# Loading adaLN's scale tiles first and running twelve first convolution tiles on scaled x

## The chip, the cores and the metric

The kernel runs on all eight cores of one Trainium2 chip. The metric is the device time of the slowest core in microseconds. Each core has TensorE (matrix products), VectorE and ScalarE (elementwise work), GpSimd, and SyncE, whose queue here issues the loads of the weights from memory into the core's own memory, the arena. Every engine works through its own list of instructions in order and waits on counters (semaphores) that other engines or transfers raise.

## The reference

Two blocks follow each other on 256 tokens of width 2048. Only the start of the first block is touched here. It is, cut to what matters:

```python
c_act = jax.nn.silu(c)
mod = c_act @ w_ada[l] + b_ada[l]                  # 2048 -> 3 * 2048
shift, scale, gate = jnp.split(mod, 3, axis=-1)
h = rms_norm(x, norm1_w[l]) * (1.0 + scale[:, None, :]) + shift[:, None, :]
proj = h @ w_in[l] + b_in[l]
(q, k, v, o, z_a, i_pre, f_pre, u, b_gate, c_gate, z_b, g_a, g_b) = jnp.split(proj, split_points, axis=-1)
h_b = b_gate * causal_depthwise_conv(c_gate * u, conv_w[l])
y_b = (h_b * jax.nn.silu(z_b)) @ w_proj_b[l]
merged = jax.nn.sigmoid(g_a) * y_a + jax.nn.sigmoid(g_b) * y_b
x = x + gate[:, None, :] * (merged @ w_out[l])
```

The row `mod` holds shift, scale and gate, 16 columns of 128 each. Everything that follows needs h, which needs scale and shift.

## The kernel before, in words

All weights are cut into tiles of 2048 x 128 numbers, 1 MB each, listed in one order by `tile_list` (L66); TILES has a name, a chunk and a kind for each. SyncE loads the tiles in that order into RAW = 5 slots in turn: the load of tile n waits until TensorE is done with the tile that had the slot before (L424 to L432). In the stretch that the change touches there are four kinds of tile:

- "full": ScalarE rounds the tile into one of HI = 3 buffers (`w_hi`, L878), VectorE subtracts to get the rest (`w_lo`, L1304), and TensorE makes 3 x 16 products with 256 tokens (L490 to L492). ScalarE then takes the result out of one of BANKS = 4 banks (`take`, L887).
- "one": the same rounding and subtraction, but TensorE multiplies with the one vector `c_act` (L496, L497, L499). The row that comes out goes through ScalarE (`take_rows`, L891), back through TensorE (`fold`, L526) and through ScalarE again into a column of `mod` (L899).
- "plain": TensorE reads the unrounded tile (L487); no rounding, no subtraction.
- "summed": VectorE multiplies the tile by `c_act` (L1299) and sums it over its 16 parts (L1300); TensorE needs only one small product (L533).

Both `prepare` functions run ahead: in step n they do the rounding, the subtraction or the sum of tile n + 2, and for that they wait until TensorE is done with tile n - 1.

The program starts with the 32 tiles of shift and scale, a shift tile and a scale tile by turns (FIRST_ADA), the first "one" and the second "plain". During these VectorE adds the squares of x (L1363), TensorE adds them over the partitions (L563), ScalarE takes the root (L985) and VectorE normalizes x (L1366, L1367). When four columns of scale and shift are there, `first_h` on ScalarE (L970) and `rest_of_h` on VectorE (L1336, L1339) make a quarter of h. This is called the loading stage here.

Then comes the convolution stage: for each of 16 groups j the four full tiles u, c, b and zb, and for the first 12 groups also one summed tile of gate (the tiles ada 32 to 43). VectorE mixes u and c through the convolution (L1396 to L1400), and multiplies by b and zb (L1409 to L1314). After group 0 TensorE computes the rows of the two small gates, and after group 1 VectorE works through a block of twelve small instructions for them (`first_gates`, L1378 to L1389). Then comes the gb/pb loop, in which a tile gb and a tile pb alternate 16 times, and the rest of the program.

## Time and profile before

| | |
|---|---|
| median of 3 runs | 2118.98 us (2118.46 to 2121.64) |
| profiled execution, its own time | 2120.72 us |
| its span, slowest core (core 4) | 2119.0 us |
| TensorE busy | 1830.4 us (86%) |
| VectorE busy | 1335.9 us (63%) |
| ScalarE busy | 918.2 us (43%) |
| loading stage | about 0 to 134 us |
| convolution stage | about 134 to 522 us |
| gb/pb loop | about 522 to 706 us |

In the rows, PE is TensorE, DVE is VectorE, ACT is ScalarE, POOL is GpSimd and SPq is SyncE's queue. L304 is line 304 of the kernel. "x18" is a number of instructions. A bracket behind an instruction is the idle time of its engine in front of it and what ended it. The granted clock is a share of TensorE's full 2.4 GHz. All rows are of core 4.

### The profile page before, as it was taken

To read this page: it belongs to the slowest core of one execution; us is meant where nothing else is said; L and a number is where in the kernel's file an instruction comes from. 1 tells how busy PE (TensorE), PEld (TensorE's weight loads), DVE (VectorE), ACT (ScalarE), POOL (GpSimd) and SP (SyncE) were. 2 spreads that over 40 slices of the span, in tenths; PEclk is the share of its full clock that TensorE was granted. 3 is DMA by queue.
4 is the path that set the end of the run, shared out by engine and by line. 5 is a ranking of instruction groups with operands and counts; after the bars stand their busy time and mean duration, and the time that the engine had idled before them with its cause. 6 is when DMAs were issued, how large, how long until landed. Compare 5 with 4: busy or idle time off the path is not lost.

```text
span 2119.0 us, 35619 instructions; the slowest of 8 cores (2104.2 to 2119.0 us)
## 1 busy us (share of the span) xinstructions
PE 1830.4 (86%) x15824; PEld 1775.8 (84%) x15824; DVE 1335.9 (63%) x1352; ACT 918.2 (43%) x1109; POOL 115.3 (5%) x113
## 2 busy tenths in 40 slices
PE   6999999999999999999999999979999978883000
PEld 4789999999999999999999999968898868872000
DVE  3667778855444455555556676567565676768777
ACT  4444443444333444555554434555656463641000
POOL 3000000000000000000000000000000000016430
PEclk9999999999999999999999999999999998897555
DMA  9975676655555444444444657533344366799997
GB/s 301 300 246 189 220 238 229 219 199 180 186 189 182 176 163 160 160 167 171 159 165 179 228 201 244 182 120 139 128 152 160 110 208 201 238 310 328 334 343 243
DMA packets 60458, 436.65 MB, mean 206 GB/s; under 512 B 6896, under 2 KB 7536, under 8 KB 7664
## 3 DMA queue, kind: packets, MB, share of 16 engines
q1 hardware_dynamic: 50208, 364.53, 49.4%
q0 software_dynamic: 9216, 67.11, 9.4%
q10 hardware_dynamic: 880, 2.71, 0.4%
q8 instruction: 125, 2.05, 0.4%
q14 instruction: 29, 0.24, 0.0%
HBM read 434.07 MB, written 0.26 MB: 205 GB/s over the span
## 4 chain that ended last, share of the span: by engine, by line
PE 72%; DMA 11%; DVE 9%; ACT 4%; issue 2%; POOL 1%; SPq 0%; DVEq 0%; POOLq 0%; ACTq 0%
PE bank L490 21%; PE bank L492 20%; PE bank L491 20%; DMA arena<-in_peer_v,arena 5%; DVE w_lo L1304 3%; DMA arena<-in_peer_u,arena 2%; ACT w_hi L878 2%; DMA arena<-in_w_ada 2%; PE bank L497 1%; POOL arena L1944 1%; PE bank L496 1%; PE bank L487 1%; PE bank L751 1%; DMA arena<-in_w_in 1%; DMA arena<-in_w_query 1%
## 5 line engine op out<-in xcount | busy, mean ns | idle before, releaser
L1304 DVE TENSOR_TENSOR w_lo<-arena,w_hi 128x2048 fp32r<-128x2048 f32 x304 | 694.1, 2290 | 480.1 <-ACT w_hi L878 475.6
L490 PE MATMUL bank<-h_hi,w_hi 128*128 128x256 f32 x3008 | 866.0, 288 | 20.4 <-DVE w_lo L1304 9.3
L492 PE MATMUL bank<-h_hi,w_lo 128*128 128x256 f32 x3008 | 854.8, 284 | 0.0
L491 PE MATMUL bank<-h_lo,w_hi 128*128 128x256 f32 x3008 | 854.8, 284 | 0.0
L490 PEld LDWEIGHTS bank<-h_hi,w_hi 128*128 128x128 f32 x3008 | 581.1, 193 | 27.2 <-issue 17.8
L878 ACT ACTIVATE w_hi<-arena 128x2048 fp32r<-128x2048 f32 x304 | 579.6, 1907 | 49.7 <-DMA arena<-in_w_ada 27.0
L491 PEld LDWEIGHTS bank<-h_lo,w_hi 128*128 128x128 f32 x3008 | 581.1, 193 | 0.3
L492 PEld LDWEIGHTS bank<-h_hi,w_lo 128*128 128x128 f32 x3008 | 580.7, 193 | 0.0
L887 ACT ACTIVATE arena<-bank,par 128x256 f32<-128x256 f32 x144 | 68.4, 475 | 390.6 <-PE bank L492 390.4
L854 PE MATMUL bank<-arena,same_token 128*32 128x512 f32 x8 | 5.3, 821 | 180.0 <-DVE arena L1855 180.0
L854 PEld LDWEIGHTS bank<-arena,same_token 128*32 128x32 f32 x8 | 1.1, 144 | 183.6 <-issue 182.2
L490 PE MATMUL bank<-branch_hi,w_hi 128*128 128x256 f32 x512 | 144.9, 283 | 0.0
L491 PE MATMUL bank<-branch_lo,w_hi 128*128 128x256 f32 x512 | 144.9, 283 | 0.0
L492 PE MATMUL bank<-branch_hi,w_lo 128*128 128x256 f32 x512 | 144.9, 283 | 0.0
L497 PE MATMUL bank<-w_hi,own_parts 128*72 128x128 f32 (+1 forms) x832 | 120.2, 235 | 18.0 <-DVE w_lo L1304 8.9
L497 PEld LDWEIGHTS bank<-w_hi,own_parts 128*72 128x72 f32 (+1 forms) x832 | 110.4, 146 | 22.1 <-issue 9.9
L496 PE MATMUL bank<-w_lo,own_parts 128*36 128x128 f32 (+1 forms) x780 | 109.6, 232 | 0.0
L1918 POOL TENSOR_TENSOR arena<-arena,masks 128x256 f32<-128x256 f32 x16 | 11.6, 736 | 1687.2 <-ACT arena L1052 1063.6
L490 PEld LDWEIGHTS bank<-branch_hi,w_hi 128*128 128x128 f32 x512 | 98.3, 192 | 0.0
L491 PEld LDWEIGHTS bank<-branch_lo,w_hi 128*128 128x128 f32 x512 | 98.3, 192 | 0.0
L492 PEld LDWEIGHTS bank<-branch_hi,w_lo 128*128 128x128 f32 x512 | 98.3, 192 | 0.0
L496 PEld LDWEIGHTS bank<-w_lo,own_parts 128*36 128x36 f32 (+1 forms) x780 | 91.3, 117 | 0.2
(370 smaller groups left out, 2269.2 us busy)
## 6 DMA issues: line engine op xcount, KB each, us to landing
arena<-in_w_in SPq DMA_DIRECT2D x216, 1024.0 KB, 5.7
arena<-in_w_ada SPq DMA_DIRECT2D x48, 1024.0 KB, 8.9
arena<-in_w_out SPq DMA_DIRECT2D x32, 1024.0 KB, 6.7
arena<-in_w_pb SPq DMA_DIRECT2D x16, 1024.0 KB, 5.5
arena<-in_w_pa SPq DMA_DIRECT2D x16, 1024.0 KB, 6.0
arena<-in_w_query SPq DMA_DIRECT2D x16, 1024.0 KB, 17.6
arena<-in_x ACTq DMA_DIRECT2D x1, 2048.0 KB, 17.7
arena<-in_x SPq DMA_DIRECT2D x1, 2048.0 KB, 15.0
```

The source lines that it names most:

```text
L487: ins = mm(bank[0:m, 0:P], operand[:, k, :], raw[s][:, k, :], start=first, stop=last)
L490: mm(bank[:, 0:T], wh, hi[:, k, :], start=first, stop=False)
L491: mm(bank[:, 0:T], wh, lo[:, k, :], start=False, stop=False)
L492: ins = mm(bank[:, 0:T], wl, hi[:, k, :], start=False, stop=last)
L496: mm(bank[0:m // 2, 0:P], operand[:, k, 0:m // 2], wl, start=False, stop=False)
L497: ins = mm(bank[0:m, 0:P], operand[:, k, :], wh, start=first, stop=last)
L751: ins = mm(banks[4 + 2 * n][:, c * P:(c + 1) * P], dC[:, 2 * n + c, :], dD[:, 4 * n + c, :], start=True, stop=True)
L878: fn(w_hi[m % HI][:, :, :], raw[SLOT[m]], ACT.Copy).then_inc(rounded, 1)
L887: fn(dst, ended(tag, i)[:, 0:T], func, **kw).then_inc(tile_evac, 1)
L1304: v.tensor_tensor(w_lo[s][:, :, :], raw[s], w_hi[m % HI][:, :, :].bitcast(F32), ALU.subtract).then_inc(split, 1)
L1918: return nc.gpsimd.tensor_tensor(view, view, b3(causal_mask, 2), ALU.mult)
L1944: nc.gpsimd.indirect_dma_start(gathered[b], None, table, bass.IndirectOffsetOnAxis(ap=idx[:, i:i + 1], axis=0)).then_inc(g_landed[b], 16)
```

## The change

The scale tiles are loaded first, all 16 of them, twelve as "one" and four as "plain". From them alone x can be normalized and scaled; that product is split into `scaled_hi` and `scaled_lo`. The 16 shift tiles follow, ten as "one" and six as "summed", and twelve full tiles (u, c, b and zb of groups 0, 1 and 2) stand between them. These twelve run on scaled x without the shift, and their results are kept aside (`kept`). The list of the first 44 tiles thus reads, by their number: 0 to 15 scale; 16, 17 shift; 18 u 0; 19 shift; 20 c 0; 21, 22 shift; 23 b 0; and so on to 40 shift; 41 c 2; 42 b 2; 43 zb 2.

What the twelve results lack is shift times their weights. So each of the twelve weight tiles is loaded a second time as a summed tile "fix", one per group in groups 3 to 14 of the convolution stage; VectorE multiplies it by the shift columns and sums it, and the sum enters as a bias when ScalarE copies the kept result (`take_kept`). The convolution of groups 0, 1 and 2 is done after groups 6, 10 and 14. The twelve summed gate tiles, which had that place, go into the gb/pb loop, one per round in its first twelve rounds. VectorE's sum of the squares (L1363) is gone; TensorE makes 16 products of the squares with ones in its place, after tile 6, and ScalarE takes the root after tile 7.

The diff, cut to its core:

```diff
-H_PARTS = [19, 21, 27]
-FIRST_ADA = [i for k in range(KT) for i in (k, KT + k)]
+AHEAD = 3
+CONV_TAGS = ("u", "c", "b", "zb")
+SHIFTS_BEFORE = [2, 1, 2, 1, 2, 2, 1, 2, 1, 2, 0, 0]
...
-    for n, i in enumerate(FIRST_ADA):
-        add("ada", i, "ada", i, "plain" if n % 2 else "one")
-    for j in range(KT):
-        for tag in ("u", "c", "b", "zb"):
+    for k in range(KT):
+        add("ada", KT + k, "ada", KT + k, "plain" if k % 4 == 3 else "one")
+    shift = 0
+    for e, n in enumerate(SHIFTS_BEFORE):
+        for m in range(n):
+            add("ada", shift, "ada", shift, "summed" if m else "one")
+            shift += 1
+        tag, j = CONV_TAGS[e % 4], e // 4
+        add(tag, j, "in", IN1[tag] + j, "full")
+    for j in range(AHEAD, KT):
+        for tag in CONV_TAGS:
             add(tag, j, "in", IN1[tag] + j, "full")
-        if j < KT - LATE_ADA:
-            add("ada", 32 + j, "ada", 32 + j, "summed")
+        e = j - AHEAD
+        if e < 4 * AHEAD:
+            add("fix", e, "in", IN1[CONV_TAGS[e % 4]] + e // 4, "summed")
...
+            if branch == "pb" and j - 1 < KT - LATE_ADA:
+                add("ada", 31 + j, "ada", 31 + j, "summed")
...
+                if n == 6:
+                    for k in range(KT):
+                        if k % 8 == 0:
+                            pe.wait_ge(squares, k // 8 + 1)
+                        ins = mm(banks[4][:, 0:T], ones[:, :], x_squares[:, k, :], start=k == 0, stop=k == KT - 1)
+                    ins.then_inc(ss_ready, 1)
...
+            def first_scaled(q):
+
+                act.wait_ge(mod_ready, q + 1)
+                act.wait_ge(xr_ready, q + 1)
+                for k in range(4 * q, 4 * q + 4):
+                    ins = fn(scaled_hi[:, k, :], x_first[:, k, :], ACT.Copy, scale=w1s[:, k:k + 1])
+                ins.then_inc(h_rounded, 1)
...
+            for n in range(FIRST):
+                tag, i = TILES[n][:2]
+                if n in (10, 12, 14, 17):
+                    first_scaled((10, 12, 14, 17).index(n))
+                for q in range(4):
+                    if n == NO["ada", 4 * q + 3] + 2:
+                        first_h(q)
+                if SUMMED[n]:
+                    take_summed(i)
+                elif tag == "ada":
+                    slot(tag, i)
+                    take_rows(tag, i, 1 if PLAIN[n] else 2)
+                else:
+                    slot(tag, i)
+                    take(tag, i, kept[:, 4 * i + CONV_TAGS.index(tag), :])
...
+            def take_kept(j):
+
+                act.wait_ge(tile_evac, NO["fix", 4 * j + 3] + 1)
+                for m, (tag, dst, func) in enumerate(CONV):
+                    buffer_free(tag, j)
+                    fn(dst, kept[:, 4 * j + m, :], func, bias=kept_bias[:, 4 * j + m:4 * j + m + 1]).then_inc(kept_in, 1)
...
+                        by = mod[:, 0:KT] if TILES[m][0] == "fix" else cact[:, :]
+                        link(v.tensor_tensor(raw[s], raw[s], by.unsqueeze(2).broadcast_to([P, KT, P]), ALU.mult))
...
+            def rest_of_scaled(q):
+
+                dve.wait_ge(mod_ready, q + 1)
+                dve.wait_ge(h_rounded, q + 1)
+                for k in range(4 * q, 4 * q + 4):
+                    ins = v.scalar_tensor_tensor(out=scaled_lo[:, k, :], in0=x_first[:, k, :], scalar=w1s[:, k:k + 1],
+                                                 in1=scaled_hi[:, k, :].bitcast(F32), op0=ALU.mult, op1=ALU.subtract)
+                ins.then_inc(h_split, 1)
```

Three places in the engines' lists show the change. The first is ScalarE in the loading stage, around the root of the mean square (the second `ACT_TABLE_LOAD`, with the table that the root needs). In the kernel before:

```order
L899 ACTIVATE mod<-bank,par 128x1
L891 ACTIVATE rows<-bank 1x128
L878 ACTIVATE w_hi_60<-arena 128x2048
L899 ACTIVATE mod<-bank,par 128x1
L891 ACTIVATE rows<-bank 2x128
L985 ACT_TABLE_LOAD
L985 ACTIVATE arena<-bank,eps_col 128x256
L899 ACTIVATE mod<-bank,par 128x1
L891 ACTIVATE rows<-bank 1x128
L878 ACTIVATE w_hi_59<-arena 128x2048
```

And now, where the `rows` in front of the table load is that of tile 7 and the `w_hi` behind the root is that of tile 10:

```order
L906 ACTIVATE w_hi_58<-arena 128x2048
L927 ACTIVATE mod<-bank,par 128x1
L919 ACTIVATE rows<-bank 1x128
L1034 ACT_TABLE_LOAD
L1034 ACTIVATE arena<-bank,eps_col 128x256
L906 ACTIVATE w_hi_59<-arena 128x2048
L927 ACTIVATE mod<-bank,par 128x1
L919 ACTIVATE rows<-bank 2x128
L927 ACTIVATE mod<-bank,par 128x1
L919 ACTIVATE rows<-bank 2x128
L994 ACTIVATE scaled_hi<-arena,w1s 128x256 x4
L906 ACTIVATE w_hi_58<-arena 128x2048
```

The root has moved from tile 12 of 32 to behind tile 7, and the row of that tile, the rounding of tile 10 and the four parts of scaled x stand around it in one line.

The second is VectorE among the shift tiles. In the kernel before, a piece in the middle of the loading stage (`w_lo` is the subtraction of a tile, 128x256 x4 and the row behind it a quarter of h):

```order
L1304 TENSOR_TENSOR w_lo_51<-arena,w_hi_59 128x2048
L1325 SCALAR_TENSOR_TENSOR w1s<-mod,par 128x4
L1336 TENSOR_SCALAR arena<-arena,w1s,mod 128x256 x4
L1339 TENSOR_TENSOR h_lo<-arena,h_hi 128x1024
L1304 TENSOR_TENSOR w_lo_53<-arena,w_hi_58 128x2048
L1336 TENSOR_SCALAR arena<-arena,w1s,mod 128x256 x4
L1339 TENSOR_TENSOR h_lo<-arena,h_hi 128x1024
L1304 TENSOR_TENSOR w_lo_50<-arena,w_hi_60 128x2048
```

And now, from tile 28 to tile 33 (the pair L1359, L1360 is the sum of a shift tile):

```order
L1364 TENSOR_TENSOR w_lo_52<-arena,w_hi_59 128x2048
L1364 TENSOR_TENSOR w_lo_53<-arena,w_hi_60 128x2048
L1359 TENSOR_TENSOR arena<-arena,cact 128x2048
L1360 TENSOR_REDUCE arena<-arena 128x128
L1364 TENSOR_TENSOR w_lo_50<-arena,w_hi_59 128x2048
L1408 TENSOR_SCALAR arena<-arena,w1s,mod 128x256 x4
L1411 TENSOR_TENSOR h_lo<-arena,h_hi 128x1024
L1364 TENSOR_TENSOR w_lo_51<-arena,w_hi_60 128x2048
L1364 TENSOR_TENSOR w_lo_52<-arena,w_hi_58 128x2048
```

Where every second tile was plain and needed nothing of VectorE, each tile now needs a subtraction or a sum.

The third is VectorE in the gb/pb loop. Before, two rounds (L1432 is the product of the gate and the branch):

```order
L1304 TENSOR_TENSOR w_lo_52<-arena,w_hi_60 128x2048
L1304 TENSOR_TENSOR w_lo_53<-arena,w_hi_58 128x2048
L1432 TENSOR_TENSOR arena<-arena 128x256
L1304 TENSOR_TENSOR w_lo_49<-arena,w_hi_59 128x2048
L1304 TENSOR_TENSOR w_lo_50<-arena,w_hi_60 128x2048
L1432 TENSOR_TENSOR arena<-arena 128x256
```

And now two of the first twelve rounds, each beginning with the subtraction of a pb tile:

```order
L1364 TENSOR_TENSOR w_lo_52<-arena,w_hi_60 128x2048
L1359 TENSOR_TENSOR arena<-arena,cact 128x2048
L1360 TENSOR_REDUCE arena<-arena 128x128
L1364 TENSOR_TENSOR w_lo_49<-arena,w_hi_59 128x2048
L1518 TENSOR_TENSOR arena<-arena 128x256
L1364 TENSOR_TENSOR w_lo_50<-arena,w_hi_60 128x2048
L1359 TENSOR_TENSOR arena<-arena,cact 128x2048
L1360 TENSOR_REDUCE arena<-arena 128x128
L1364 TENSOR_TENSOR w_lo_52<-arena,w_hi_59 128x2048
L1518 TENSOR_TENSOR arena<-arena 128x256
```

The sum of a gate tile now stands between the subtraction for pb and that for the next gb.

## Rows read from the trace of the kernel before

**Rows 1.** The page's first part: busy time, share of the span, instructions.
```profile
PE 1830.4 (86%) x15824; PEld 1775.8 (84%) x15824; DVE 1335.9 (63%) x1352; ACT 918.2 (43%) x1109; POOL 115.3 (5%) x113
```

**Rows 2.** Busy time by stage: loading, first convolution tiles, the gb/pb loop.
```profile
core 4: us, PE busy (x) PEld busy (x) DVE busy (x) ACT busy (x) POOL busy (x), PEclk, DMA share, GB/s
0.00:134.00 134.00, 109.15 (x1117) 88.43 (x1118) 66.14 (x51) 61.82 (x108) 17.97 (x33) 0.99 0.95 307
134.00:214.00 80.00, 74.48 (x606) 72.59 (x605) 60.62 (x58) 32.19 (x33) 0.00 (x0) 0.98 0.50 178
522.00:706.00 184.00, 184.00 (x1536) 184.00 (x1535) 80.17 (x48) 71.34 (x64) 0.00 (x0) 1.00 0.52 183
```

**Rows 3.** Groups by form, 0 to 135 us: busy us, mean ns.
```profile
L1304 DVE TENSOR_TENSOR w_lo<-arena,w_hi 128x2048 fp32r<-128x2048 f32 x18 | 41.2, 2291 | 56.8 <-ACT w_hi L878 56.8
L878 ACT ACTIVATE w_hi<-arena 128x2048 fp32r<-128x2048 f32 x19 | 36.2, 1906 | 29.7 <-DMA arena<-in_w_ada 27.0 <-DMA arena<-in_w_in 2.7
...
L970 ACT ACTIVATE h_hi<-arena,mod,w1s 128x256 fp32r<-128x256 f32 x16 | 8.3, 588 | 1.4 <-DVE w1s L1325 1.4
...
L1363 DVE TENSOR_REDUCE arena<-arena 128x256 f32<-128x4096 f32 x1 | 7.2, 7211 | 0.0
...
L1367 DVE TENSOR_TENSOR arena<-arena 128x4096 f32<-128x4096 f32 x1 | 4.4, 4424 | 0.0
...
L1336 DVE TENSOR_SCALAR arena<-arena,w1s,mod 128x256 f32<-128x256 f32 x12 | 4.1, 410 | 0.0
...
L1339 DVE TENSOR_TENSOR h_lo<-arena,h_hi 128x1024 fp32r<-128x1024 f32 x3 | 3.7, 1225 | 0.1
...
L1366 DVE RECIPROCAL arena<-arena 128x256 f32<-128x256 f32 x1 | 1.7, 1746 | 0.0
```

**Rows 4.** Instructions in time, ScalarE, loading stage: start us, duration us.
```profile
50.42 1.91 ACT L878 ACTIVATE w_hi<-arena 128x2048 fp32r<-128x2048 f32 x1 [0.76 <-DMA arena<-in_w_ada]
...
56.99 1.92 ACT L878 ACTIVATE w_hi<-arena 128x2048 fp32r<-128x2048 f32 x1 [1.73 <-DMA arena<-in_w_ada]
...
68.26 1.28 ACT L985 ACT_TABLE_LOAD   x1
69.56 0.47 ACT L985 ACTIVATE arena<-bank,eps_col 128x256 f32<-128x256 f32 x1
```

**Rows 5.** Instructions in time, TensorE, one split and one plain tile.
```profile
27.97 0.23 PE L497 MATMUL bank<-w_hi,cact_parts 128*2 128x128 f32 x1 [1.79 <-DVE w_lo L1304]
...
29.98 0.38 PE L526 MATMUL bank<-ones,rows 1*128 1x1 f32 x2
30.29 3.65 PE L487 MATMUL bank<-arena,cact 128*1 128x128 f32 x32
```

**Rows 6.** Instructions in time, VectorE, convolution stage: one weight tile summed.
```profile
147.19 1.01 DVE L1400 SCALAR_TENSOR_TENSOR arena<-arena,par 128x256 f32<-128x256 f32 x2
148.11 2.28 DVE L1299 TENSOR_TENSOR arena<-arena,cact 128x2048 f32<-128x2048 f32 x1
150.43 3.88 DVE L1300 TENSOR_REDUCE arena<-arena 128x128 f32<-128x2048 f32 x1
154.24 2.28 DVE L1304 TENSOR_TENSOR w_lo<-arena,w_hi 128x2048 fp32r<-128x2048 f32 x1
```

**Rows 7.** Instructions in time, ScalarE: first and twelfth convolution tile taken.
```profile
139.61 0.47 ACT L887 ACTIVATE arena<-bank,par 128x256 f32<-128x256 f32 x1 [3.18 <-PE bank L492]
...
214.21 0.48 ACT L887 ACTIVATE arena<-bank,par 128x256 f32<-128x256 f32 x1 [2.12 <-PE bank L492]
```

**Rows 8.** Busy time by 2 us around VectorE's gate block (columns as above).
```profile
198.00:200.00 2.00, 0.00 (x0) 0.00 (x0) 2.00 (x2) 0.21 (x1) 0.00 (x0) 1.00 0.12 49
...
202.00:204.00 2.00, 2.00 (x11) 2.00 (x11) 1.89 (x5) 0.00 (x0) 0.00 (x0) 0.50 0.53 127
```

**Rows 9.** Instructions in time, ScalarE, the gb/pb loop: two tiles taken.
```profile
533.60 0.38 ACT L887 ACTIVATE arena<-bank 128x256 f32<-128x256 f32 x1 [3.49 <-PE bank L492]
...
539.36 0.47 ACT L887 ACTIVATE arena<-bank,par 128x256 f32<-128x256 f32 x1 [3.58 <-PE bank L492]
```

181 lines of the change are left out of this document (102 added, 79 removed).

## The prediction

> **What bounds the kernel now.** I read the busy times first: TensorE has 1830.4 of 2119.0 us, so outside the loading stage what counts is whether TensorE ever stops [rows 1]. The busy times by stage say where it is not the bound: from 0 to 134 us the transfer engines are 95% busy at 307 GB/s and VectorE has only 66 of 134 us, so the loads set the pace; in the gb/pb loop TensorE is busy for all of 184 us, VectorE for 80 [rows 2]. In the loading stage two tiles land 56.99 - 50.42 = 6.57 us apart, 3.28 us a tile [rows 4]. A full tile takes 539.36 - 533.60 = 5.76 us of TensorE [rows 9]. So TensorE's work in the loading stage is worth little, and twelve full tiles, 12 x 5.76 = 69 us, could stand there for 12 x 3.28 = 39 us of loads. With nothing else in the way the change is good for about that difference, some 30 us. The question is whether the loads still set the pace.
>
> **What VectorE has to do.** A subtraction is 2.29 us alone, 2.25 in a row of work [rows 3]; a summed tile takes 154.24 - 148.11 = 6.13 us [rows 6]. Before, of 32 tiles 16 were plain and cost VectorE nothing. Now, of the 28 tiles 16 to 43, ten are "one", twelve full and six summed: 22 x 2.25 + 6 x 6.13 = 86.3 us. To this come the quarters of h, each 4 x 0.345 + 1.23 = 2.6 us [rows 3], 10.5 for four, and the rests of scaled x, which the trace does not show. Its operation stands in the convolution, two of 256 columns in 1.01 us with a wait between [rows 6], so four cost at most 2.0; the subtraction of the same 1024 numbers costs 1.23 [rows 3]. I take 1.75, nearer to the first, 7 for four. Together about 104 us in a stretch in which the loads need 28 x 3.28 = 92. VectorE becomes the bound.
>
> **The stage, step by step** (tiles by their number in the list). Up to tile 6 little differs; its products end near 47.5 us, an estimate from its landing at 50.42 - 4 x 3.28 = 37.3 [rows 4], ScalarE's two halves of the squares and VectorE's block of small instructions (within 2).
>
> 1. TensorE makes the 16 products of the squares. A plain tile is 16 products of 128 columns in 3.65 us [rows 5]; with 256 columns that is 7.3. Then plain tile 7, 3.65, and its fold, 0.38: 58.8. VectorE's own sum of 7.2 us is gone [rows 3], but it only delayed VectorE; this one stands in TensorE's list, and ScalarE waits for tile 7 with the rounding of tile 10 behind it in its list. Two small steps, 0.5, the table load and the root, 1.28 + 0.47 [rows 4], the rounding, 1.91, VectorE's 2.29: 65.3. VectorE has idled some 11 us.
> 2. To the weights of tile 18, the first full one: reciprocal 1.75, normalizing 4.42 [rows 3], five subtractions 11.2, three rests of scaled x 5.3, one summed tile 6.13: 28.8. ScalarE makes four parts of scaled x in 2.06 (8.3 for 16) [rows 3], then rounds, 1.91; twice VectorE waits for that pair, 5 us together: 99.
> 3. The fourth quarter of scaled x comes only now: 2.06 on ScalarE, 1.75 on VectorE, 103. Tile 18 ends near 105.
> 4. VectorE up to tile 43: 20 subtractions 45.0, five summed 30.7, three quarters of h 7.9: 83.6, to 187. Where ScalarE does a quarter of h between two roundings, or holds a rounding until TensorE has given a buffer back, VectorE waits 1 to 2 us; carried through list by list I count 7 in all: 194. With no wait at all 187, with twice as many 201.
> 5. TensorE has tile 41 from 189.5 (its weights are ready two subtractions before the last); 41, 42, 43 take 17.3: the twelfth convolution tile ends at 207.
> 6. TensorE now stands still repeatedly, 2 to 5 us before tiles 18, 23, 28, 31 and 41. Before, the stretch 198 to 200 without work was followed by a granted clock of 0.50, the 1.2 GHz level, from 202 to 204 [rows 8]. At that level 3.5 us of work lose about half. Four such falls, about half of it on the path: 3 us. The twelfth tile ends at 210.
>
> The Trainium skill ("TensorE: Matmul & The Clock Gate", section "Why this matters for your kernels") advises against gaps between bursts of matmuls since the clock then falls back. The row at 202 us agrees, and the step above is priced by it alone.
>
> In the kernel before, the twelfth convolution tile is taken at 214.2 [rows 7]. But it has done more by then: from the first tile's start at 139.61 - 5.76 = 133.9, twelve tiles make 203.0; the other 11.2 us are the small gates' rows, two summed tiles and the stop at VectorE's block. After the change these come in groups 3 and 4, at the same price. So this stage gives (210 + 11.2) - 214.2 = +7 us. It is even at 203, and the whole change, with the two terms below, at 194.
>
> A rule would make it less. The Trainium skill ("VectorE: DVE Perf Modes", section "The perf-mode tier table") has the reduction run at the basic rate only, as the fp32 tensor-tensor does, and its rules for authors advise against it on a hot path. At that rate the reduction would be some 2.3 us, an estimate from that page, and a summed tile 4.5. Six of them would save 10 us here and the waits of the loop below, and the time would come out near 2119. The row has 3.88 us for the reduction beside 2.28 for the product of as many numbers [rows 6], so the measurement decides, and I give this no chance.
>
> **The convolution stage after that.** TensorE had no stop there after 214 us. The groups have the same tiles as before, with "fix" where the gate tile was: nothing. Three times the convolution of a kept group is added, some 4 us of VectorE in a round of 23.3 us that has 19.5; two subtractions must be ready 11.5 us later and come about 1 us early. I put 1 us in all (0 to 6).
>
> **The gb/pb loop.** Twelve summed tiles come in. Each costs TensorE 0.2, 2.6 together, if VectorE keeps up: its round is 2 x 2.25 + 6.13 + 0.43 = 11.1 of 11.7 us. But the list has three tiles a round and three buffers, so the rounding of a pb tile has to wait until the pb tile before is done. From that end: ScalarE's take 0.3 and rounding 1.9, VectorE's subtraction 2.3, the summed tile 6.1, the subtraction for the next gb tile but one 2.3: 12.9. Then this gb tile and its pb tile, 11.5: two rounds in 24.4 us, 12.2 each, against 11.52 now. 12 x 0.68 = +8 us (2.6 if it hides, 18 if each round loses 1.5).
>
> **Sum.** +7 + 1 + 8 = +16 us on the profiled execution's own 2120.7, which is 1.7 above the median of the runs: 2136.7 there, 2135 against the median of 2119.
>
> **The rivals.**
> - *VectorE runs through* (the other side). If ScalarE's roundings were always ready, VectorE's list from 43 us on (30 subtractions 67.5, six summed 36.8, and 24 for the rest) would end at 171; the last two full tiles bring the twelfth end to 183. Then (183 - 203) + 9 = -11: 2108; at the pace of the loads alone (tile 43 lands at 37 + 37 x 3.28 = 158, its product ends 10 later) near 2093. For it: VectorE idled 57 us of the first 135 [rows 3], there is room to move. Against: ScalarE is one list, with the row of tile 7, the root and the quarters in front of roundings. It decides once the twelfth tile ends before 194.
> - *Even.* The waits are half of mine (end at 200) and the loop's are hidden (2.6): 0.6, with 1 for the kept groups: 2119.6.
> - *Both engines late.* The clock falls at every stop and TensorE's lateness is passed on to ScalarE's roundings by the three buffers: the end at 220, the loop loses 1.3 a round: 17 + 2 + 16 = 35: 2154. For it: the row at 0.50; against: from 134 to 214 us TensorE stood still for 5.5 of 80 us at a mean clock of 0.98 [rows 2].
>
> **How the numbers follow.** My forecast 0.58 (2126 to 2146), VectorE running through 0.17, even 0.14, both late 0.11. The range leaves out the best part of the first rival and the worst of the last: 2108 to 2150. A measurement of this kernel can tell 0.2%, 4.2 us, from no change. The forecast and the last rival are slower, 0.69, and a little of the even case makes 0.72; faster 0.17; the rest, 0.11, within.
>
> **What would show it.** In the profile after: VectorE over 90% busy from about 85 to 195 us and the transfer share well below 0.95 there; the table load of the root behind a stop of ScalarE near 59 us; the first full tile taken near 105, the twelfth near 210 (by 194 I am wrong about the sign); several stretches at 0.50; in the gb/pb loop rounds of 12.2 us with TensorE waiting for the subtraction at every second gb tile, and VectorE over 90% busy. Wrong in the loop alone would be rounds of 11.75. If TensorE stops in the convolution stage at groups 6, 10 and 14, the kept groups cost more than I said.

## The result and the profile after

The changed kernel is slower: 1.0116 of the time before, 95% interval 1.0097 to 1.0135, where both were timed on one chip (medians 2144.1 and 2119.6 us). In the first comparison, of fewer runs, the ratio was 1.011 (1.0062 to 1.0159); its profiled execution took 2145.63 us. Runs in which the cores of a die had a lower clock throughout are left out of all these numbers, and so are cores 0 and 1 of the kernel before with its gate sums in gb/pb, whose granted clock was 0.81 from 110 to 270 us. The prediction was 2135 (2108 to 2150), ratio 1.0075: the side was right, the size 9 us short.

The cores' spans go from 2134.6 to 2143.8 us, the slowest is core 2. All rows of after are of that core. The first part of the page (busy time, share of the span, instructions) answers to [rows 1]:

```profile
PE 1829.3 (85%) x15686; PEld 1784.5 (83%) x15686; DVE 1455.0 (68%) x1412; ACT 936.7 (44%) x1147; POOL 144.3 (7%) x113
```

TensorE is busy as long as before (1830.4), VectorE 119 us longer, and the span has grown by 25: what was added shows as TensorE standing still or, as the next rows show, working at a lower clock. The busy times by stage, with the gb/pb loop in the third row, answer to [rows 2]:

```profile
0.00:134.00 134.00, 96.05 (x898) 87.51 (x899) 81.13 (x67) 63.84 (x94) 17.71 (x33) 0.89 0.79 254
134.00:214.00 80.00, 69.12 (x608) 67.74 (x607) 63.11 (x38) 38.55 (x52) 0.00 (x0) 0.91 0.74 241
546.00:724.00 178.00, 170.92 (x1421) 170.59 (x1421) 140.40 (x67) 68.45 (x72) 0.00 (x0) 1.00 0.67 243
```

Two things are to be seen. In the loading stage the transfers no longer set the pace (they are busy for 0.79 of the time at 254 GB/s, before 0.95 and 307), and the granted clock is 0.89 and 0.91, where it was 0.99 and 0.98. In the loop TensorE stands still for 7.1 of 178 us, where it never stood still.

Where the time was lost is read from three moments in each kernel, each a mean over the eight cores of the profiled execution: the taking of the twelfth convolution tile, the end of the convolution stage (the last group is mixed), and the gb/pb loop from its first product of gate and branch (L1432, in after L1518) to its last.

| | before | after | after, second profile |
|---|---|---|---|
| root of the mean square | 68.3 | 61.1 | 61.5 |
| first convolution tile taken | 138.1 | 106.7 | 107.2 |
| twelfth taken | 212.9 | 213.9 | 214.4 |
| convolution stage ends | 516.9 | 530.2 | 530.7 |
| gb/pb loop, its length | 167.1 | 177.7 | 177.7 |
| last product of ga and pa | 1294.9 | 1318.8 | 1319.3 |
| mean span | 2113.0 | 2138.8 | 2137.7 |

The convolution stage ends 13.3 us late, the loop adds 10.6, together 23.9, and 23.9 is the lateness 600 us further on (1318.8 - 1294.9). Up to there nothing else matters; the 1 to 2 us that the mean span has on top of it come later, and their cause stays open.

**The root.** Instructions in time (start, duration, in a bracket the idle time before and what ended it), first TensorE's, then ScalarE's, the last one VectorE's. They answer to the plain tile in [rows 5] and the root in [rows 4]:

```profile
47.25 8.00 PE L589 MATMUL bank<-arena,ones 128*128 128x256 f32 x32
55.19 3.65 PE L504 MATMUL bank<-arena,cact 128*1 128x128 f32 x32
...
59.19 0.26 ACT L927 ACTIVATE mod<-bank,par 128x1 f32<-128x1 f32 x1 [9.62 <-PE bank L543]
...
60.91 0.47 ACT L1034 ACTIVATE arena<-bank,eps_col 128x256 f32<-128x256 f32 x1
61.28 1.90 ACT L906 ACTIVATE w_hi<-arena 128x2048 fp32r<-128x2048 f32 x1
...
63.21 2.29 DVE L1364 TENSOR_TENSOR w_lo<-arena,w_hi 128x2048 fp32r<-128x2048 f32 x1 [11.32 <-ACT w_hi L906]
```

TensorE's 16 products of the squares and the plain tile stand between ScalarE and the next rounding; ScalarE idles 9.62 us and VectorE 11.32.

**The loading stage.** TensorE's stops from 94 to 200 us that last over half a microsecond (two more pairs, at 138 and 173 us, are left out; they read like the second):

```profile
97.06 0.56 PE L550 MATMUL bank<-ones,arena 128*128 128x1 f32 x2 [5.02 <-DVE arena L1360]
99.22 0.55 PE L507 MATMUL bank<-scaled_hi,w_hi 128*128 128x256 f32 x1 [1.09 <-issue]
117.84 0.35 PE L550 MATMUL bank<-ones,arena 128*128 128x1 f32 x2 [0.69 <-DVE arena L1360]
120.04 0.35 PE L507 MATMUL bank<-scaled_hi,w_hi 128*128 128x256 f32 x1 [1.54 <-DVE w_lo L1364]
...
152.28 0.38 PE L543 MATMUL bank<-ones,rows 2*128 2x1 f32 x2 [2.30 <-ACT rows L919]
154.54 0.35 PE L507 MATMUL bank<-scaled_hi,w_hi 128*128 128x256 f32 x1 [1.89 <-DVE w_lo L1364]
...
193.13 0.35 PE L550 MATMUL bank<-ones,arena 128*128 128x1 f32 x2 [0.69 <-DVE arena L1360]
195.33 0.35 PE L507 MATMUL bank<-scaled_hi,w_hi 128*128 128x256 f32 x1 [1.54 <-DVE w_lo L1364]
```

They come in six pairs. First comes a wait for the sum of a shift tile or for a row (0.69 us in four of them, 5.02 in the first, 2.30 in the fourth), then the small products that follow, then a wait of 1.09 to 1.89 us in front of a full tile, for its weights where the profile names what ended it. Together they last 19.2 us. What follows a pair is in the busy times by microsecond, around the second one (the third column from the end is the granted clock):

```profile
117.00:118.00 1.00, 0.31 (x5) 0.19 (x2) 1.00 (x2) 1.00 (x3) 0.00 (x0) 1.00 0.84 287
...
119.00:120.00 1.00, 0.00 (x0) 0.00 (x0) 1.00 (x2) 1.00 (x4) 0.00 (x0) 1.00 0.86 287
...
121.00:122.00 1.00, 1.00 (x6) 1.00 (x6) 1.00 (x1) 1.00 (x3) 0.00 (x0) 0.50 0.90 336
122.00:123.00 1.00, 1.00 (x7) 1.00 (x6) 0.10 (x1) 1.00 (x1) 0.00 (x0) 0.50 1.07 410
123.00:124.00 1.00, 1.00 (x7) 1.00 (x6) 0.45 (x1) 0.51 (x1) 0.00 (x0) 0.50 0.97 352
124.00:125.00 1.00, 1.00 (x10) 1.00 (x10) 1.00 (x1) 0.00 (x0) 0.00 (x0) 0.97 1.06 328
```

At 0.50, which is 1.2 GHz, TensorE makes 6 or 7 products in a microsecond, and 10 behind it. Every core has six such falls, the last of them beginning between 193 and 199 us. Counted in slices of half a microsecond from 90 to 196 us and averaged over the cores, 21.7 us are spent at 0.50; before, it was 1.3 us. At half the clock 21.7 us are at most 10.8 us of work not done.

The takes of the first and the twelfth convolution tile answer to [rows 7]:

```profile
107.16 0.38 ACT L915 ACTIVATE arena<-bank 128x256 f32<-128x256 f32 x1 [2.34 <-PE bank L509]
...
214.36 0.38 ACT L915 ACTIVATE arena<-bank 128x256 f32<-128x256 f32 x1 [3.57 <-PE bank L509]
```

**The gb/pb loop.** TensorE's waits from 560 to 706 us (in total, times, longest):

```profile
PE bank L507 <- DVE w_lo L1364: 5.9, 5, 1.2
```

Two rounds, ScalarE, then VectorE, then TensorE's stop; the takes of gb and pb answer to [rows 9]:

```profile
595.88 0.38 ACT L915 ACTIVATE arena<-bank 128x256 f32<-128x256 f32 x1 [3.48 <-PE bank L509]
596.16 1.91 ACT L906 ACTIVATE w_hi<-arena 128x2048 fp32r<-128x2048 f32 x1
...
620.70 0.38 ACT L915 ACTIVATE arena<-bank 128x256 f32<-128x256 f32 x1 [3.48 <-PE bank L509]
...
598.10 2.29 DVE L1364 TENSOR_TENSOR w_lo<-arena,w_hi 128x2048 fp32r<-128x2048 f32 x1 [1.38 <-ACT w_hi L906]
600.31 2.28 DVE L1359 TENSOR_TENSOR arena<-arena,cact 128x2048 f32<-128x2048 f32 x1
602.62 3.88 DVE L1360 TENSOR_REDUCE arena<-arena 128x128 f32<-128x2048 f32 x1
606.41 2.29 DVE L1364 TENSOR_TENSOR w_lo<-arena,w_hi 128x2048 fp32r<-128x2048 f32 x1
...
608.85 0.36 PE L507 MATMUL bank<-h_hi,w_hi 128*128 128x256 f32 x1 [1.20 <-DVE w_lo L1364]
```

From the take of a pb tile through the rounding, the subtraction, the summed tile and the next subtraction to TensorE's first product are 608.85 - 595.88 = 12.97 us, then two tiles and the small product: 620.70 - 595.88 = 24.82 us for two rounds.

### The profile page after: what moved, and what is told of

Read it like the earlier page. It is cut to its first block, busy times and chain, and to the rows that moved or that the text cites. A ratio compares the mean times of both kernels' runs of the same rounds, so it can differ in the third digit from the quotient of the medians.

```text
span 2143.8 us, 35493 instructions; the slowest of 8 cores (2134.6 to 2143.8 us)
## 1 busy us (share of the span) xinstructions
PE 1829.3 (85%) x15686; PEld 1784.5 (83%) x15686; DVE 1455.0 (68%) x1412; ACT 936.7 (44%) x1147; POOL 144.3 (7%) x113
## 4 chain that ended last, share of the span: by engine, by line
PE 68%; DVE 12%; DMA 8%; ACT 5%; issue 4%; POOL 3%; ACTq 0%; DVEq 0%; POOLq 0%
PE bank L507 19%; PE bank L509 19%; PE bank L508 19%; DMA arena<-in_peer_v,arena 5%; DVE w_lo L1364 3%; POOL arena L2030 3%; ACT w_hi L906 3%; DVE arena L1360 2%; PE bank L514 1%; DMA live_ones<-in_live_ones 1%; DVE arena L1359 1%; PE bank L513 1%; PE bank L779 1%; DMA arena<-in_peer_u,arena 1%; DMA arena<-in_w_query 1%
## 5 line engine op out<-in xcount | busy, mean ns | idle before, releaser
L1364 DVE TENSOR_TENSOR w_lo<-arena,w_hi 128x2048 fp32r<-128x2048 f32 x310 | 707.1, 2290 | 403.2 <-ACT w_hi L906 399.7
L507 PE MATMUL bank<-h_hi,w_hi 128*128 128x256 f32 x2816 | 813.3, 289 | 25.4 <-DVE w_lo L1364 16.3
L509 PE MATMUL bank<-h_hi,w_lo 128*128 128x256 f32 x2816 | 801.1, 284 | 0.0
L508 PE MATMUL bank<-h_lo,w_hi 128*128 128x256 f32 x2816 | 801.1, 284 | 0.0
L906 ACT ACTIVATE w_hi<-arena 128x2048 fp32r<-128x2048 f32 x310 | 590.7, 1906 | 23.4 <-DMA arena<-in_w_ada 12.7
L507 PEld LDWEIGHTS bank<-h_hi,w_hi 128*128 128x128 f32 x2816 | 544.9, 193 | 33.1 <-issue 18.6
L508 PEld LDWEIGHTS bank<-h_lo,w_hi 128*128 128x128 f32 x2816 | 545.1, 194 | 0.3
L509 PEld LDWEIGHTS bank<-h_hi,w_lo 128*128 128x128 f32 x2816 | 544.4, 193 | 0.0
L915 ACT ACTIVATE arena<-bank,par 128x256 f32<-128x256 f32 x132 | 62.7, 475 | 361.4 <-PE bank L509 358.5
L1360 DVE TENSOR_REDUCE arena<-arena 128x128 f32<-128x2048 f32 x34 | 131.2, 3858 | 1.2
```

Source lines behind the costliest of these rows:

```text
L507: mm(bank[:, 0:T], wh, hi[:, k, :], start=first, stop=False)
L508: mm(bank[:, 0:T], wh, lo[:, k, :], start=False, stop=False)
L509: ins = mm(bank[:, 0:T], wl, hi[:, k, :], start=False, stop=last)
L906: fn(w_hi[m % HI][:, :, :], raw[SLOT[m]], ACT.Copy).then_inc(rounded, 1)
L915: fn(dst, ended(tag, i)[:, 0:T], func, **kw).then_inc(tile_evac, 1)
L1360: v.tensor_reduce(w_sum[m % HI], raw[s].rearrange("p k c -> p c k"), AX.X, ALU.add).then_inc(split, 1)
```

## The experiments

There are twelve runs, each against the kernel before on the same chip; the last is the changed kernel itself, timed again. The chips differ: before took 2119.8 and 2119.6 us on one chip and 2114.0 on another, where four kernels ran (marked * in the table). So times are compared as ratios; moments of a marked kernel and an unmarked one differ by some 2 us for the chip alone. "From first to twelfth" is the stretch between the takes of the first and the twelfth convolution tile, and "at 0.50" the time at half the clock from 90 to 196 us; both are means over the cores. The rows shown are of core 2 of each kernel.

| kernel | ratio (95%) | from first to twelfth | twelfth | at 0.50 | loop |
|---|---|---|---|---|---|
| before | 1 | | 212.9 | 1.3 | 167.1 |
| after | 1.0116 (1.0097 to 1.0135) | 107.2 | 214.4 | 21.3 | 177.7 |
| gate sums apart | 1.0078 (1.0062 to 1.0094) | 107.1 | 213.3 | 22.2 | 169.1 |
| before, gate sums in gb/pb | 1.0036 (1.0009 to 1.0063) | | | | 177.7 |
| no summed shift tiles | 1.0064 (1.0050 to 1.0079) | 103.1 | 204.2 | 3.4 | 177.7 |
| squares summed by VectorE | 1.0112 (1.0096 to 1.0128) | 107.2 | 212.4 | 25.4 | 177.7 |
| root early * | 1.0095 (1.0079 to 1.0111) | 107.3 | 205.9 | 22.6 | 177.7 |
| TensorE kept busy * | 1.0101 (1.0076 to 1.0126) | 101.4 | 206.3 | 8.5 | 177.7 |
| halved sums | 1.0062 (1.0046 to 1.0078) | 107.1 | 212.5 | 23.9 | 171.0 |
| three remedies * | 1.0026 (1.0001 to 1.0051) | 102.7 | 196.1 | 2.6 | 169.1 |
| two groups ahead * | 1.0010 (0.9999 to 1.0021) | | | | 169.1 |
| all remedies, six halved sums | 1.0006 (0.9996 to 1.0017) | 101.4 | 200.9 | 9.6 | 169.1 |
| all remedies, three halved sums | 1.0002 (0.9974 to 1.0030) | 101.7 | 196.8 | 3.0 | 169.1 |

### The loop's chain of 24.4 us: gate sums apart, and gate sums in the kernel before

The first edit spreads the gate sums: eight in every second round of gb/pb, eight in every second round of ga/pa.

```diff
-LATE_ADA = 4
+LATE_ADA = 8
+LATE_AT = {2 * n: 3 * KT - LATE_ADA + n for n in range(LATE_ADA)}
+PB_AT = {2 * n: 2 * KT + n for n in range(KT - LATE_ADA)}
...
-            if branch == "pb" and j - 1 < KT - LATE_ADA:
-                add("ada", 31 + j, "ada", 31 + j, "summed")
+            if branch == "pb" and j - 1 in PB_AT:
+                add("ada", PB_AT[j - 1], "ada", PB_AT[j - 1], "summed")
...
```

> The changed kernel, with its twelve summed gate tiles no longer one in each of the first twelve gb/pb rounds: eight stand in every second gb/pb round, and the other four join the four that the ga/pa loop had, so that eight stand there in every second round. Theory (a chain over two rounds: the pb tile's end, ScalarE's rounding, VectorE's subtraction, sum and subtraction, two tiles of TensorE, 24.4 us for two rounds): with a round without a sum in between the chain has room, so from the first to the last product of gate and branch the gb/pb loop takes about 169 us instead of 177.6 in the changed kernel (167.1 before), the ga/pa loop 1 us more, and the whole about 8 us less than the changed kernel's 2144, near 2136. Rival (each summed tile costs its 0.9 us wherever it stands): nothing gained, 2144.

The second does this part of the change alone: the kernel before, with its twelve gate sums moved from the convolution groups to the first twelve gb/pb rounds.

```diff
-        if j < KT - LATE_ADA:
-            add("ada", 32 + j, "ada", 32 + j, "summed")
...
+            if branch == "pb" and j - 1 < KT - LATE_ADA:
+                add("ada", 31 + j, "ada", 31 + j, "summed")
...
```

> The kernel before, with one part of the change alone: its twelve summed gate tiles go from the convolution stage into the first twelve gb/pb rounds; loading stage and first tiles as before. Theory (the loop pays by its own chain): the convolution stage ends 2.6 us earlier, the gb/pb loop takes 177.6 us instead of 167.1, together +8 us, near 2127. Rival (the loop was late only since VectorE came into it behind): about 0, 2119.

With a sum in every second round the loop takes 169.1 us, TensorE has no stop in it that the trace shows, and the time is 8 us less than after's (1.0078 against 1.0116), as the theory said. In the kernel before, the move alone makes the loop 177.7 us, as long as in the changed kernel to a tenth. TensorE's waits from 560 to 700 us there answer to those shown of the changed kernel (5.9 us in five):

```profile
PE bank L490 <- DVE w_lo L1304: 5.7, 5, 1.2
```

The convolution stage, without its gate sums, ends 7.2 us earlier (510.3 against 517.5), where 2.6 were expected. Both are means of cores 2 to 7. Some 5 us of the 7.2 come before the twelfth convolution tile, where TensorE's stop behind VectorE's gate block falls from 2.99 to 0.91 us (core 4) and no stretch at 0.50 follows it. So the move by itself costs 10.6 - 7.2 = 3.4 us, and the whole time agrees (medians 2124.0 and 2119.8 us; by the ratio's interval 2 to 13 us). In the changed kernel the fix tiles stand where the gate sums stood, so nothing is given back.

So the loop's loss of 10.6 us belongs to one part of the change and needs nothing of the rest. With every second round free 2.0 us of it are left (169.1 - 167.1), for eight sums.

### Who holds the loading stage: no summed shift tiles

```diff
-            add("ada", shift, "ada", shift, "summed" if m else "one")
+            add("ada", shift, "ada", shift, "one")
```

> The changed kernel with the six summed shift tiles as tiles of kind one: VectorE has 6 x (6.1 - 2.25) = 23 us less among the first 44 tiles, ScalarE six roundings more (11 us), TensorE about 6 x 2 = 12 us more. Theory (VectorE's list is the bound of that stretch): the twelfth convolution tile, taken at 214.4 us in the changed kernel, is taken 7 to 15 us earlier, the whole near 2134. Rival (TensorE, slowed by its clock, is the bound): it is taken 5 to 12 us later, near 2153.

VectorE loses 6 x 3.84 us of work (6.13 - 2.29), TensorE gets some 2 us more for each of the six, and the twelfth tile comes 10.2 us earlier than in the second profile of after. Of these, 6.1 us are there at the first convolution tile already (101.1 against 107.2): the sum of tile 17, which TensorE waited 5.02 us for, is one of the six. The stretch from first to twelfth gives the other 4.1. Stops that are left (one at 93 us and two more of 0.61 us, at 134 and 187, are left out):

```profile
114.27 0.36 PE L507 MATMUL bank<-scaled_hi,w_hi 128*128 128x256 f32 x1 [0.61 <-DVE w_lo L1364]
...
144.34 0.38 PE L543 MATMUL bank<-ones,rows 2*128 2x1 f32 x2 [0.61 <-ACT rows L919]
146.60 0.36 PE L507 MATMUL bank<-scaled_hi,w_hi 128*128 128x256 f32 x1 [1.89 <-DVE w_lo L1364]
167.35 0.35 PE L507 MATMUL bank<-scaled_hi,w_hi 128*128 128x256 f32 x1 [0.61 <-DVE w_lo L1364]
```

The single stops of 0.61 us leave the clock alone; the one pair, at 144 and 147 us, is followed by the one fall that is left (3.4 us at 0.50). TensorE is now 95% busy from 100 to 200 us, and the transfers are near their old share again (0.94 from 100 to 150 us). This run alone does not tell whether VectorE's work or the falls had been the price, since both went together. The next three do.

### The root: squares summed by VectorE, and the root early

The first gives VectorE's single sum of the squares back, in step 5 of its list, and lets TensorE make one product of it in front of tile 7:

```diff
                 if n == 6:
-                    for k in range(KT):
...
-                        ins = mm(banks[4][:, 0:T], ones[:, :], x_squares[:, k, :], start=k == 0, stop=k == KT - 1)
-                    ins.then_inc(ss_ready, 1)
+                    pe.wait_ge(summed, 1)
+                    mm(banks[4][:, 0:T], ones[:, :], start_sum, start=True, stop=True).then_inc(ss_ready, 1)
...
+                if n == 5:
+                    dve.wait_ge(squares, 2)
+                    v.tensor_reduce(start_sum, x_squares.rearrange("p k t -> p t k"), AX.X, ALU.add).then_inc(summed, 1)
```

> The changed kernel with one part undone: VectorE sums the squares again (7.2 us, now behind tile 6, where it stood idle), TensorE makes one product instead of 16. Theory (TensorE's 7.3 us of products hold ScalarE, and so VectorE idles 11 us before the rounding of tile 10): the root comes 5 to 7 us earlier, the twelfth convolution tile 4 to 6 us earlier, near 2139. Rival (the 7.2 us only go back into VectorE's full list): no gain, 2144 or up to 2149.

It moved the root by 1.7 us at most (59.8), where 5 to 7 were expected; other kernels with the same code up to there have it between 60.2 and 61.5. VectorE, TensorE and ScalarE in time show why:

```profile
42.60 7.19 DVE L1418 TENSOR_REDUCE arena<-arena 128x256 f32<-128x4096 f32 x1
...
49.85 1.22 PE L588 MATMUL bank<-arena,ones 128*128 128x256 f32 x2 [3.00 <-DVE arena L1418]
...
57.04 0.26 ACT L925 ACTIVATE mod<-bank,par 128x1 f32<-128x1 f32 x1 [7.94 <-PE bank L544]
```

TensorE stands still for VectorE's sum, with the plain tile 7 queued behind, and ScalarE's list has the row of tile 7 in front of the root. The product was in the wrong place: the wait simply changed its name. The second edit puts the product behind tile 7. Against the first:

```diff
-                if n == 6:
+                if n == 7:
                     pe.wait_ge(summed, 1)
...
```

> The changed kernel with the squares summed by VectorE behind tile 6 and the one product of TensorE behind plain tile 7, not in front of it as in squares_dve, where TensorE stood still for the sum and then made tile 7 at the 1.2 GHz level. Theory (the late root is what VectorE idles for, some 10 us): the root ends near 53 us instead of 61.4, the first full tile is taken near 100 instead of 107, the twelfth near 207 instead of 214, the whole near 2137. Rival (behind it VectorE's list is full and takes the gain back): root early, but the twelfth tile not more than 2 us earlier, 2142.

Now the root is taken at 52.6, the first convolution tile at 98.6 and the twelfth at 205.9, all three 8.5 to 9 us earlier than in the second profile of after; from first to twelfth nothing changes (107.3). The chip of this run was the quicker one, and the next run, on the same chip and with after's code up to the root, tells its share: its root is at 59.4 and its first tile at 104.9. So the edit is worth 6.8 us at the root and some 6 at the first tile, and the other 2 us are the chip's. The time gains 4.5 us (1.0095 against 1.0116), with an uncertainty of about as much.

### The clock alone: TensorE kept busy

Eight small products of ones with ones, written to a bank that nothing reads, are put in front of TensorE's wait for each of the six summed shift tiles. They do no useful work.

```diff
+                if n < FIRST:
+                    for _ in range(8):
+                        mm(banks[5][:, 0:P], ones[:, :], ones[:, :], start=True, stop=True)
                 pe.wait_ge(tile_evac, n - BANKS + 1)
                 pe.wait_ge(split, SPLIT_NO[n] + 1)
```

> The changed kernel with eight added products of ones (128 columns, about 1.8 us, results unused) on TensorE in front of the wait for each of the six summed shift tiles, where TensorE stood still for 7.8 us in all and the granted clock fell. Theory (the falls to 1.2 GHz hold TensorE back, and it holds the roundings back): the clock stays at 1.00 in most of 110 to 200 us and the twelfth tile is taken 3 to 5 us earlier, near 2140. Rival (VectorE's list alone sets the pace): clock at 1.00, same time, 2144; if the products come in the way, up to 2149.

The time at 0.50 falls from 21.3 to 8.5 us and the stretch from first to twelfth from 107.2 to 101.4, with VectorE's work unchanged. The chip doesn't explain it, since root early, on the same chip, has 107.3. The busy times from 100 to 200 us, first of the second profile of after, then of this kernel:

```profile
100.00:150.00 50.00, 45.55 (x406) 44.68 (x407) 42.39 (x24) 24.45 (x37) 0.00 (x0) 0.89 0.71 233
150.00:200.00 50.00, 41.35 (x366) 40.38 (x363) 41.28 (x25) 26.32 (x35) 0.00 (x0) 0.90 0.77 259
```

```profile
100.00:150.00 50.00, 46.19 (x455) 45.52 (x455) 44.26 (x26) 27.69 (x40) 0.00 (x0) 0.98 0.76 255
150.00:200.00 50.00, 48.59 (x461) 48.09 (x460) 39.80 (x22) 24.47 (x34) 0.00 (x0) 0.98 0.71 251
```

VectorE's waits between the take of the first tile and the weights of the twelfth fall too, from 14.7 to 10.6 us in the mean of the cores: 4 us had been passed on to it. So some 6 us of the stage are the clock's. In the whole time the interval is too wide to show as much (1.0101 against 1.0116), because one of the five runs took 2144.7 us; the other four lie between 2130.9 and 2134.2, and by its median the kernel has 1.0087, 6 us less than after. The moments of the stage show it without that doubt.

### The length of the sums alone: halved sums

```diff
-                        v.tensor_reduce(w_sum[m % HI], raw[s].rearrange("p k c -> p c k"), AX.X, ALU.add).then_inc(split, 1)
+                        for k in (8, 4, 2):
+                            link(v.tensor_tensor(raw[s][:, 0:k, :], raw[s][:, 0:k, :], raw[s][:, k:2 * k, :], ALU.add))
+                        v.tensor_tensor(w_sum[m % HI], raw[s][:, 0, :], raw[s][:, 1, :], ALU.add).then_inc(split, 1)
```

> The changed kernel with one edit: the sum over the 16 parts of a summed tile is not one reduction (3.88 us) but four additions that each halve the tile (1024, 512, 256, 128 numbers; from the row of 1.23 us for 1024 numbers some 1.25 + 0.65 + 0.35 + 0.2 = 2.45 us). A summed tile then takes 4.7 us of VectorE and not 6.13. Theory (the length of the sums is what TensorE waits for): six sums give back 8 us in the loading stage, and fewer stops end in the low clock; the chain over two gb/pb rounds is 24.4 - 1.4 = 23.0, under TensorE's own 23.5, so the loop falls from 177.7 to about 170. Together 16 us: ratio 1.0035 (1.002 to 1.006). Rival (TensorE's stops come from the order of the list and three buffers, whatever a sum takes): 3 us in the stage, 4 in the loop: ratio 1.0075.

The four additions take 2.74 us in place of 3.8. The loop falls to 171.0, as the theory said; the stage hardly moves (twelfth 212.5, and 107.1 from first to twelfth), as the rival said; the ratio of 1.0062 lies between the two. VectorE and TensorE in time, around the second pair of stops:

```profile
112.18 2.42 DVE L1361 TENSOR_TENSOR arena<-arena 128x1024 f32<-128x1024 f32 x3
114.63 0.29 DVE L1362 TENSOR_TENSOR arena<-arena 128x128 f32<-128x128 f32 x1
115.83 2.29 DVE L1366 TENSOR_TENSOR w_lo<-arena,w_hi 128x2048 fp32r<-128x2048 f32 x1 [0.91 <-ACT w_hi L906]
...
113.62 0.37 ACT L915 ACTIVATE arena<-bank 128x256 f32<-128x256 f32 x1
113.89 1.91 ACT L906 ACTIVATE w_hi<-arena 128x2048 fp32r<-128x2048 f32 x1
...
115.99 0.38 PE L543 MATMUL bank<-ones,rows 2*128 2x1 f32 x2 [0.39 <-ACT rows L919]
118.27 0.36 PE L507 MATMUL bank<-scaled_hi,w_hi 128*128 128x256 f32 x1 [1.90 <-DVE w_lo L1366]
```

The sum is ready before TensorE needs it. Now VectorE waits 0.91 us for a rounding that ScalarE could begin only behind the take of the full tile before, since the three buffers were in use until then. From the take, 113.62, the rounding and the subtraction need until 118.12. In that time TensorE has the small tiles between two full ones and nothing else: a "one" and a summed tile, under 3 us. So it stops for 0.39 + 1.90 = 2.29 us, where it stopped for 0.69 + 1.54 = 2.23 in after, and the clock falls as often. In after the two waits had ended together at this place, the rounding at 117.53 us and the sum at 117.70, so that a shorter sum alone sets nothing free:

```profile
115.61 1.92 ACT L906 ACTIVATE w_hi<-arena 128x2048 fp32r<-128x2048 f32 x1
113.91 3.79 DVE L1360 TENSOR_REDUCE arena<-arena 128x128 f32<-128x2048 f32 x1
```

This also fits the run without summed tiles: two "one" tiles fill nearly the whole of that time, and 0.61 us is left of the stop. Between two full tiles a summed shift tile costs the stage nothing by its sum; it costs because it gives TensorE too little to do. Tile 17, in front of the first full tile, is the exception: there TensorE waits for the sum itself, and with halved sums 3.90 us in place of 5.02.

### Put together: three remedies, two groups ahead, six and three halved sums

The kernel with three remedies has the edits of gate sums apart, no summed shift tiles and root early. Two groups ahead has the same and, cut to its core:

```diff
-AHEAD = 3
+AHEAD = 2
...
-SHIFTS_BEFORE = [2, 1, 2, 1, 2, 2, 1, 2, 1, 2, 0, 0]
+SHIFTS_BEFORE = [2, 2, 2, 3, 2, 3, 2, 0]
...
```

The last two kernels have the edits of gate sums apart, root early, TensorE kept busy and halved sums, and the one with three sums also:

```diff
-            add("ada", shift, "ada", shift, "summed" if m else "one")
+            add("ada", shift, "ada", shift, "summed" if m and e in (2, 5, 9) else "one")
```

The three remedies together:

> The changed kernel with the gate sums as in gates_apart, no summed shift tiles as in shift_no_sums, and the root as in root_early. Theory (three separate stretches: 8 + 11 + 7 us): near 2118, the kernel before at 2119. Rival (without the sums TensorE is the bound from the first full tile on and the root's gain is lost before it): near 2125.

Only two groups run ahead:

> As all_three, with eight first tiles (groups 0 and 1) instead of twelve, so four second loads fewer. Theory (without sums TensorE is the bound among these tiles, 5.76 us each as anywhere else, so each full tile moved there is worth nothing more): within 3 us of all_three. Rival (the gain is the work covered by loads, 5.76 - 3.28 us a tile): 10 us slower than all_three.

All remedies, with the six sums and with three:

> All the remedies with the six summed shift tiles kept: halved sums, gate sums in every second round of the gb/pb and ga/pa loops, the root early by VectorE's one sum of the squares, eight small products of ones in front of each wait for a summed shift tile. Against the run with all three remedies and no summed shift tiles (ratio 1.0026, TensorE busy 94% from 90 us on) each of six tiles costs TensorE 0.2 and not 2.4 us and VectorE 4.7 and not 2.3. Theory (TensorE bounds that run, VectorE has room for 15 us in 110): about 8 us less: ratio 0.999 (0.997 to 1.001). Rival (VectorE's list becomes the bound again): ratio 1.003 to 1.006.

> The same as the run with all remedies and halved sums, but only three of the six second shift tiles are summed (those in front of b 0, c 1 and c 2), the others are "one". TensorE has 6.6 us less to do than with no summed tile, VectorE 7 us more, in stretches where it was 70% busy. Theory (work shared between the two engines): 5 us less than 1.0026, ratio 1.000 (0.998 to 1.0015), between or below the runs with six and with none. Rival (the order of waits, not the work, holds TensorE): no gain, 1.0026 or more.

The gains add up nearly: the single remedies are worth 0.0038 (gates), 0.0052 (no sums) and 0.0021 (root) against 1.0116, together 0.0111; the kernel with all three has 0.0090 less, with an interval of 0.0025 on each side. That ratio is the rival's 2125 us rather than the theory's 2118, but the rival's reason fails, for the root's gain is not lost: the twelfth tile comes 8.1 us earlier than without summed shift tiles alone (196.1 against 204.2), of which some 2 are the chip's. Two groups ahead is no slower than three (1.0010 against 1.0026): the four full tiles that it moves back into the convolution stage had been worth nothing among the loads, as its theory said, and not the 10 us of the rival. But none of the four is measurably faster than the kernel before. With three sums the convolution stage ends at 511.8, 5.1 us earlier than before; the loops of gb/pb and ga/pa take 169.1 each in place of 167.1 and 167.9 and give 3 of it back, where the gate sums now stand. In the six-sum kernel the pairs of stops are back in part (9.6 us at 0.50). The expected 8 us from sharing the work between TensorE and VectorE did not come in that kernel: its ratio, 1.0006, is 4 us below that of three remedies, which the intervals can't tell from nothing. The kernel with three sums came out as its theory said (1.0002 for 1.000), but with an interval that takes in its rival too.

The changed kernel itself was run beside the last three, to have its ratio and its moments on their chip:

> The changed kernel itself, beside the others on one chip. Of its first five runs only two were undisturbed, so its ratio was known to +-0.5% alone, and the milestones of runs on different chips are compared with a doubt of some 2 us. Every theory expects a ratio of 1.011 (1.009 to 1.013) and the twelfth convolution tile taken near 214 us; what it settles is how much of a difference to the runs beside it belongs to the chip.

## Why the prediction was right, and where it was off

**The loop** (predicted +8, measured +10.6) was right in its mechanism. The chain was put at 12.9 + 11.5 = 24.4 us; it is 12.97 + 11.85 = 24.82. The second part was short by the small product of the summed tile, some 0.3 us, which had been counted under another case. Six pairs of rounds then give 6 x (24.82 - 23.04) = 10.7. The price of a hidden loop, 2.6 us for twelve sums, is near what the kernel with every second round free has, 2.0 for eight. VectorE was busy for 86.34 of 98 us in the full rounds (570 to 668 us), 88% and not the 90% that was to be a sign: the chain held the loop and not VectorE's work. That the loss had nothing to do with the rest of the change was tested with the kernel before.

**The kept groups** (predicted +1): the twelfth tile comes 1.0 us later than before, and the 11.2 us of other work that stood ahead of it before are still to come, so the stage up to there costs 12.2; the end of the convolution stage is late by 13.3. That leaves 1.1. The trace shows half of it: from 214 to 530 us TensorE has one stop of 0.50 us, at 435 us, besides the 2.99 us behind VectorE's gate block that it had before.

**The stage up to the twelfth tile** (predicted +7, measured +12.2) is where the size failed. Its steps by their numbers:

Steps 1 and 2, the root and the way to tile 18, held: the plain tile's products begin at 55.19 and its fold, put at 58.8, ends at 59.15; the root ends at 61.38 (61.1), VectorE is free again at 65.50 (65.3), the weights of tile 18 at 99.1 (99). Step 3 had its end at 105; the take at 107.16 (here) and 106.7 (mean) is 2 us late, since the first of the six falls lay just on it: the product at 99.22 takes 0.55 us, the later ones 0.35. Step 4 had VectorE's list end at 194, with 7 us of waits; it ended at 199.84, with 14.5 us of waits from 105 to 194. Step 5's 17.3 us for the last three tiles are 19.0 (214.36 - 195.33), since a stretch at 0.50 lies on their beginning.

Step 6 is what was mis-sized. It saw the stops and the falls, but counted four and set them at 3 us. There were six, 21.7 us at 0.50, and the run with the clock kept up, where four of the six are gone, gives back 6 us. The lost work was passed on: TensorE gave its buffers back later, ScalarE rounded later, and VectorE waited. Of the waits that step 4 lacked, some 4 us go when the clock is kept up; the other 3 stay and are step 4's own. Without falls, steps 3 to 5 had put 102 us between the first and the twelfth tile (105 to 207); with the clock kept up it is 101.4. That this kernel takes the twelfth tile at 206.3 is luck in part, since its chip was the quicker one by some 2 us. Had the prediction put the falls at 6 us, it would have had about 2138; most of the rest is the take of the first tile, 2 us late, and the loop, 2.6.

The deeper reading, that VectorE becomes the bound, was half right. From 105 to 194 us it was busy for 74.49 of 89 us, 84%, not over 90%:

```profile
105.00:194.00 89.00, 77.23 (x718) 75.36 (x716) 74.49 (x43) 42.26 (x59) 0.00 (x0) 0.92 0.76 245
```

Neither engine was full. Besides the clock, what held the stage was the way from TensorE's end of a full tile through take, rounding and subtraction to the next full tile, against too little of TensorE's own work in between: shorter sums left it at 107.1 us; more work for TensorE in their place, with one fall left, made it 103.1. The prediction had written down this very chain for the loop and had not laid it against the stage.

**The rivals.** VectorE running through (2108) failed at the twelfth tile, which had to come before 194. Even (2119.6) asked for half the waits and a hidden loop and got twice the waits. Both late (2154) had the mechanism right, falls that are passed on to ScalarE's roundings, and its price too high: end at 220 against 213.9, loop +16 against +10.6.

**The rule on reductions.** The rows of after have 3.58 to 3.90 us for the reduction again, beside 2.28 for the product of as many numbers. The Trainium skill ("VectorE: DVE Perf Modes", "The perf-mode tier table") lists the fp32 reduction at the same basic rate as the fp32 tensor-tensor, which would have made a summed tile some 4.5 us, an estimate from that page. So its rule does not hold for this form of reduction. The halved sums make a summed tile 5.0 us (2.28 + 2.74), and the time then is 1.0062, not even: the loop gains 6.7 us, the stage 2. So even with sums near that price the case built on them would have missed, since the stage does not follow the length of the sums.

**The rule on gaps.** The time at 0.50 went from 21.3 to 8.5 us when the waits were filled with empty products, and to 3.4 when all but one of the pairs of stops went. This agrees with the advice against gaps between bursts of matmuls that the prediction took from the Trainium skill ("TensorE: Matmul & The Clock Gate", "Why this matters for your kernels").

## What to carry to other kernels

Where an engine's work is taken away to make room, lay the chain "end of a tile, take, round, subtract, next tile" against what that engine has left to do between. If the chain is longer, the saved work turns into a stop, and shortening work that stands outside the chain does not shorten the stop. Price a stop of TensorE with the slow stretch that comes behind it, and with its passing on to the engines that wait for TensorE's buffers. One cheap extra item in every round of a full pipeline can lengthen each round (here 10.6 us for twelve), while an item in every second round cost little more than its own small product (2.0 us for eight).

## What the runs showed of the hardware

In the loading stage each pair of stops of TensorE (0.69 and 1.54 us with two small products between, and longer ones) was followed by the 0.50 level on every core; single stops of 0.61 us were not. A stop costs more than itself: 19.2 us of stops brought 21.7 us at half the clock, and with 8.5 us of these left the stage was 6 us shorter. Empty products ahead of the first stop of a pair took four of the six falls away, though a stop of 0.65 or 0.76 us was left in each of the four places. A reduction over the strided axis of a tile takes 3.58 to 3.90 us for 2048 numbers a partition, four additions that halve the tile 2.74. The same program was 5.6 us quicker on one chip than on another (2114.0 against 2119.6), as much as most of these edits gain.
